# Three attentions of a three-layer block: the reciprocals of the softmax sums, written 64 wide and turned by one transpose

## What was changed

VectorE's reciprocal reads each of the two sums 64 times over and writes 2 x 64 values per partition instead of 2. TensorE then turns that block of 128 x 128 by one transpose, where before it multiplied each of the two columns, read 64 times over, with the identity. The result in `out[:, 128:256]` is the same. The same three edits stand in all three attentions; here they are in "gqa" (in "na" the target is `out[s]` and the source `inv[:, s]`).

```diff
-        inv = st.sb("inv", [P, 2, 2])
+        inv = st.sb("inv", [P, 2, 2, HEAD])
...
                     pe.wait_ge(r_ready, n + 1)
-                    for h in range(2):
-                        last = pe.matmul(out[h * HEAD:(h + 1) * HEAD, P:2 * P], inv[:, n % 2, h:h + 1].to_broadcast([P, HEAD]), ident[:, :],
-                                         start=True, stop=True)
-                    last.then_inc(pv_done, 1)
+                    pe.transpose(out[:, P:2 * P], inv[:, n % 2].rearrange("p h w -> p (h w)"), ident[:, :]).then_inc(pv_done, 1)
...
                 def inverse(n):
                     dve.wait_ge(p_ready, 2 * n + 2)
-                    dve.reciprocal(inv[:, n % 2], total[:, n % 2]).then_inc(r_ready, 1)
+                    dve.reciprocal(inv[:, n % 2], total[:, n % 2].unsqueeze(2).to_broadcast([P, 2, HEAD])).then_inc(r_ready, 1)
```

More of the change, by code:

```diff
@@ L523, in neighbour_pairs @@
         probsT = spare.take([P, 12, P]).rearrange("p (s h i) q -> p s h i q", s=2, h=2)
-        low, total, inv = st.sb("low", [P, 2, 2]), st.sb("total", [P, 2, 2]), st.sb("inv", [P, 2, 2])
+        low, total, inv = st.sb("low", [P, 2, 2]), st.sb("total", [P, 2, 2]), st.sb("inv", [P, 2, 2, HEAD])
         inv_rows = st.sb("inv_rows", [P, 2, P])
@@ L600, in combine @@
                     pe.wait_ge(r_ready, n + 1)
[L601 to L604, removed]
+                    pe.transpose(out[s][:, P:2 * P], inv[:, s].rearrange("p h w -> p (h w)"), ident[:, :]).then_inc(pv_done, 1)
                 score(0)
```

## The program it belongs to

```python
p = jax.nn.softmax(s, axis=-1).astype(v.dtype)      # s: scores of one block of 128 queries
o = jnp.einsum('bkgqs,bskd->bqkgd', p, v)           # heads are 64 wide
```

## Where the time went without the edit

| | before |
|---|---|
| time, median of 3 runs | 3805.52 us (3803.55 to 3809.72) |
| the profiled execution | 3806.18 us, span 3804.3 us |
| TensorE busy over the span | 3365.0 us (88%) |
| VectorE busy over the span | 1560.9 us (41%) |
| "gqa", 1498 to 1882 us: TensorE, VectorE, ScalarE busy | 381.71, 244.71, 219.24 of 384 us |
| "na", 392 to 550 us: TensorE, VectorE, ScalarE busy | 157.95, 109.42, 110.23 of 158 us |
| "mla", 2883 to 3031 us: TensorE, VectorE, ScalarE busy | 143.41, 91.34, 75.49 of 148 us |

### Profiler output for the unedited kernel

The page is one execution under the profiler, slowest core; times in us unless marked ns, Lnnn a source line. Parts: engine busy times, 40 slices in busy tenths (PEclk is TensorE's granted clock), DMA queues, the critical chain, the costliest instruction groups (busy, mean ns, idle before and its releaser), DMA issues. The chain is left out here.

```text
span 3804.3 us, 52164 instructions
## 1 busy us (share of the span) xinstructions
PE 3365.0 (88%) x21186; PEld 1745.6 (46%) x21186; DVE 1560.9 (41%) x2617; ACT 822.6 (22%) x1813; POOL 264.3 (7%) x299
## 2 busy tenths in 40 slices
PE   7999999699999698999996999996999938786996
PEld 3444665333333344777653333333556628453332
DVE  3760666411101674666564111014324694453214
ACT  0000650100000123555401000001334432110112
POOL 1000300210000000000002100000000000003110
PEclk9999999799999898999997999997999969898998
DMA  9980211699999511000116999995212020419996
GB/s 383 355 297 6 85 67 67 251 417 427 425 420 400 198 61 74 1 2 1 45 67 257 413 427 425 423 397 206 96 46 101 1 100 4 160 72 337 419 417 256
DMA packets 146710, 818.43 MB, mean 215 GB/s; under 512 B 29891, under 2 KB 35651, under 8 KB 100390
## 3 DMA queue, kind: packets, MB, share of 16 engines
q1 hardware_dynamic: 117494, 737.20, 48.6%
q0 software_dynamic: 25808, 68.88, 4.7%
q10 hardware_dynamic: 3168, 8.96, 0.6%
HBM read 752.52 MB, written 82.55 MB: 220 GB/s over the span
## 5 line engine op out<-in xcount | busy, mean ns | idle before, releaser
L2256 PE MATMUL m_yp<-m_w,m_hidT 128*32 128x512 f32 (+2 forms) x2248 | 378.9, 596 | 10.3 <-issue 4.4
L2233 PE MATMUL m_up<-m_w,m_xT 128*32 128x512 f32 (+2 forms) x1792 | 304.6, 606 | 24.9 <-DMA m_w<-in_moe_w_up 24.9
L2233 PE MATMUL m_gp<-m_w,m_xT 128*32 128x512 f32 (+2 forms) x1792 | 302.1, 597 | 8.3 <-DVE m_xT L1877 4.9
L2014 DVE TENSOR_TENSOR m_hid<-m_sg,m_up 128x512 f32<-128x512 f32 x42 | 28.9, 688 | 576.0 <-PE m_up L2233 576.0
L2009 DVE TENSOR_TENSOR m_yt<-m_yp,keep_flat 128x512 f32<-128x512 f32 x128 | 82.5, 686 | 399.9 <-PE m_yp L2256 391.7
L415 PE MATMUL front_acc<-front_hT,front_wt 128*128 128x512 f32 x512 | 223.8, 598 | 5.8 <-DMA front_wt<-in_na_w_qkv 5.8
L2256 PEld LDWEIGHTS m_yp<-m_w,m_hidT 128*32 128x32 f32 (+2 forms) x2248 | 121.5, 124 | 219.5 <-issue 214.0
L2233 PEld LDWEIGHTS m_up<-m_w,m_xT 128*32 128x32 f32 (+2 forms) x1792 | 104.5, 126 | 219.4 <-issue 219.4
L2311 ACT ACTIVATE m_sg<-m_gp 128x512 f32<-128x512 f32 (+1 forms) x64 | 33.5, 524 | 772.0 <-PE m_gp L2233 551.7
L1197 PE MATMUL n_acc<-n_wt,n_hT 128*128 128x512 f32 (+2 forms) x512 | 192.2, 531 | 2.3 <-DMA n_wt<-in_w_in 1.6
L2233 PEld LDWEIGHTS m_gp<-m_w,m_xT 128*32 128x32 f32 (+2 forms) x1792 | 99.1, 124 | 205.5 <-issue 199.5
(11 more groups left out here) (490 smaller groups left out, 4808.0 us busy)
## 6 DMA issues: line engine op xcount, KB each, us to landing
m_w<-in_moe_w_gate SPq DMA_DIRECT2D x64, 2048.0 KB, 28.0
m_w<-in_moe_w_up SPq DMA_DIRECT2D x64, 2048.0 KB, 25.9
m_w<-in_moe_w_down SPq DMA_DIRECT2D x64, 2048.0 KB, 29.7
v<-in_ada_w SPq DMA_DIRECT2D x40, 1024.0 KB, 12.7
m_w<-in_moe_w_gate SPq DMA_DIRECT2D x32, 1024.0 KB, 26.6
m_w<-in_moe_w_up SPq DMA_DIRECT2D x32, 1024.0 KB, 27.8
m_w<-in_moe_w_down SPq DMA_DIRECT2D x32, 1024.0 KB, 30.3
v<-in_w_mod SPq DMA_DIRECT2D x24, 1024.0 KB, 11.0
```

The lines of the kernel that those rows point to most:

```text
L2233: last = pe.matmul(acc[part, 0:F], xT[:, j, k, part], w[:, place_of[m_, r][0], k * F:(k + 1) * F], start=k == 0, stop=k == KC - 1)
L2256: last = pe.matmul(yp[e][part, :], hidT[:, k, part], w[:, place_of["d", r][0], k * D + e * 512:k * D + (e + 1) * 512], start=k == 0, stop= ...
```

## Expected

The prediction took TensorE to bound all three attentions before, with VectorE becoming the limit in "na". Its terms, -7 ("gqa") + 6 ("na") + 3 ("mla"), gave about 2 us slower, 3808 us; range 3797 to 3820 us.

## On the chip

New time over old: 0.9968, so close to no change.

The changed kernel takes 3790.87 us (median of 5 runs, 3784.37 to 3791.27) against 3804.81 us before (median of 5, 3803.55 to 3809.72). The ratio is 0.9968, with a 95% interval of 0.9957 to 0.9978: 13.9 us or 0.32% faster. The prediction was 3808 us, "within 0.2%", with a range that began at 3797.

A forecast was written before the change was run, and what follows sets the result against it.

The forecast's parts named there:

- The price of each instruction: Per unit: one transpose for four records saves TensorE some 0.11 us; the 128-value reciprocal takes 0.95 us, 0.80 more than before.
- The one way to a faster kernel that the prediction gave a time for: Wide reciprocal clearly under 0.95 us, VectorE under TensorE everywhere, 160 units save 0.11 us each: 3788 us; chance of faster 0.07.
- "gqa", a gain of 7 us: In "gqa" the longer reciprocal fits in VectorE's 1.44 us wait; TensorE stays the limit and 64 units give back 7 us.
- "na", a loss of 6 us because VectorE becomes the limit: In "na" 51 us more make VectorE 161 us, over the stage's 158; about 164 with gaps, TensorE's saving worth nothing.
- "mla", a net loss of 3 us: In "mla" units with few keys, the longer reciprocal delays the next maximum, costing more than TensorE's 3 us saving; net loss 3.

## Review

### Why the prediction was wrong

**The outcome and its cause.** The kernel became 13.9 us faster (3804.81 to 3790.87 us). The main cause is TensorE's saving: one transpose in place of four matmul records frees about 0.11 us in each unit of the two longer attentions, where TensorE sets the pace. "na" fell from 155.9 to 150.2 us and "gqa" from 380.6 to 373.9. With the transpose kept and the wide reciprocal taken away they took 149.4 and 373.8 us; with the wide reciprocal kept and the two products put back, 156.6 and 380.6. So the transpose makes the gain, and VectorE's longer instruction takes at most 0.8 us of it in either of these stages.

**The price of each instruction: right.** The reciprocal was estimated at 0.95 us from two narrower ones and measured 0.943. The saving on TensorE, estimated at 0.11 us per unit, gave 6.7 us in the 64 units of "gqa". The one way to a faster kernel that the prediction gave a time for, 3788 us, was a reciprocal that takes clearly less than 0.95 us because it reads only two different values. The kernel came near that time (3790.87) without it: the reciprocal cost what it was expected to cost.

**"gqa", a gain of 7 us: right** (6.7). VectorE's wait ahead of the row maximum fell from 1.44 to 0.54 us and the maximum still waited for its scores.

**"na", a loss of 6 us because VectorE becomes the limit: this step failed.** It gained 5.7, and these 11.7 us are most of the miss. The prediction added 64 x 0.80 = 51 us to VectorE's busy time of 109.42 and found 161, over the 158 us of its window, and with small gaps about 164. VectorE's busy time in the stage measured 146.81 us after the change: it grew by 38.5 us, 0.60 per unit. Busy time is not a sum of costs. Where an instruction is followed by a wait, its whole recorded length counts; where the next follows at once, that one starts about 0.08 us before the end of the first. In most units VectorE had two waits before, which are now nearly all closed, and other instructions are recorded shorter too, such as the copy behind the reciprocal with 0.49 us after 0.54. The price is read from start to start: a full unit of VectorE takes 2.42 us without a gap, and the same kind of unit lasted 2.68 us before and 2.57 with the transpose alone. It fits.

**It fits only just.** The unit that is shortest for TensorE takes 2.12 us with the transpose alone and 2.28 with the whole change, with VectorE at work without a gap; there VectorE does set the pace, and the longer units behind it make that good. One more reciprocal of 32 values per unit, 0.21 us from start to start, made "na" 7.6 us longer (157.8 us), with VectorE busy for 157.08 of it. So on average some 0.09 us per unit were left. The prediction was wrong on the side of the limit, not in naming the engine that comes next.

**"mla", a net loss of 3 us: right in kind, 1.7 measured.** The prediction had 3 us saved by TensorE and so 6 lost to the longer reciprocal. The transpose alone saves 2.2 us there, and with the transpose in place the wide reciprocal costs 144.6 - 140.7 = 3.9 (2.6 with the two products put back). In units with few keys the next scores are ready before the reciprocal is through, and the masks, maxima and exponentials behind it run late: the weight loads of the scores wait 4.8 us for the exponentials, where they waited 1.2 before and with the transpose alone.

**What no step foresaw.** The three attentions explain 10.7 of the 13.9 us; alone they would have brought the kernel to about 3794 us, still under the 3797 at which the prediction's range began. The rest lies where nothing was edited. In the last stretch of the program, 55.7 us before and 52.5 after, the runs with other edits took 52.5 (the wide reciprocal alone, which gained nothing in the attentions), 53.0 (the transpose alone) and 53.2 us (the change in "na" alone), and 56.4 us with the whole change and one more reciprocal. So it does not follow the change. The waits of that stretch show it as VectorE's wait for the gathered rows' sums on TensorE (engine, line, waited for: us in total, times, longest); before, and after:

```profile
DVE n_z L781 <- PE n_y L741: 14.6, 3, 9.2
...
DVE n_z L775 <- PE n_y L735: 11.4, 2, 9.2
```

and with the whole change and one more reciprocal in "na":

```profile
DVE n_z L776 <- PE n_y L736: 15.2, 4, 9.2
```

In each of the six traces, of the kernels before and after and of four variants, the stretch is 41.1 or 41.2 us longer than this wait, so the wait is the whole of the difference. Each kernel has one trace, and whether the short or the long stretch goes with the kernel or with the single execution is not shown: 25 executions of the unchanged kernel spread from 3802.16 to 3809.04 us. Why it differs stays open, as do shifts of 1 to 3 us in other unedited stretches. They blur every total by a few microseconds: with the change in "na" alone the kernel gained 10.4 us, of which "na" accounts for 5.6. The stage lengths, not the totals, tell the theories apart here.

### What to carry to other kernels

When an instruction on the second-busiest engine is to grow, don't add its growth to that engine's busy time: lay its work for one unit end to end, start to start, and compare that with the period of the same unit, shortened by what the change saves on the limiting engine. Where units differ in size, do it for each kind and compare over a whole round of them: here the fullest unit had room (2.42 of 2.57 us) and the shortest had not (2.28 against 2.12). And where a program is a chain of stages, time the edited stage in the trace: here the unedited ones moved a trace by up to 5 us either way, beside a gain of 13.9.

### What the runs showed of the hardware

A reciprocal costs VectorE far more per value than a copy: 154 ns for 2 values per partition, 203 for 8, 353 for 32 and 943 for 128, so about 6.3 ns a value, where a copy of 512 values out of PSUM in "gqa" took 679 ns, 1.3 ns a value. At 128 values, reading each of two sums 64 times over gave no discount against the line of the narrower ones (0.95 us). One of 32 values read from a single sum took 294 ns, 59 less than the one of 32 different values; whether the repeated reading or its place among other instructions makes that difference is not shown. The Trainium skill, "VectorE: DVE Perf Modes", section "Walkthrough: the 8-slice pipeline in each mode", describes the reciprocal as an iterated divide with a repeat count of 8. The trace fits that: a value costs 4.7 times what a copied one does.

VectorE's recorded instructions overlap at their seams: in the packed units the next one starts 0.07 to 0.09 us before the recorded end of the one ahead. By the Trainium skill, "VectorE: DVE Perf Modes", section "Two Vector instructions with no wait between them", an instruction starts only after all earlier ones have ended where it is held, for instance when its operands begin in another quadrant of partitions than those of earlier ones. All operands of VectorE in "na" begin at partition 0, and the trace agrees: the copy starts at 470.70 us, the reciprocal ahead of it runs from 469.84 for 0.94 us.
